# Norm 2 of a fused decoder block: transposes moved from TensorE to transposing transfers, and several transfers reordered or cut in pieces

### What does this kernel compute?

```python
h = rmsnorm(x, norm1_g) * (1.0 + sc1) + sh1          # sc, sh, gt: six vectors, silu(c) @ w_ada + b_ada
q, k, v, glu, gates = split(h @ w_in)
a  = rmsnorm(diff_attention(q, k, v)) @ w_o_attn     # 4 heads, causal, bucketed bias
cv = silu(layernorm(causal_conv31(glu))) @ w_o_conv + b_o_conv
y  = sigmoid(g_attn) * a + sigmoid(g_conv) * cv
x  = x + gt1 * (y @ w_out)
h2 = rmsnorm(x, norm2_g) * (1.0 + sc2) + sh2
fg, fu = split(h2 @ w_ffn_in)                        # 1024 -> 2 x 2816
x  = x + gt2 * ((silu(fg) * fu) @ w_ffn_out)
return rmsnorm(x, final_g)
```

### What was edited?

- Norm 2: ScalarE (not GpSimd) multiplies the tile by the factor into XSF. SyncE then transposes XSF by a transposing transfer straight into H2T, and ScalarE and VectorE apply scale and shift in place in H2T, one tile later in their lists than before. TensorE's transposes of norm 2 are gone, and so are their PSUM banks.
- `w_out` is loaded in four pieces, each behind one of the last four gate weights, not whole ahead of them.
- Each quarter of `w_ffn_out` is loaded in four pieces; in FF1 one piece goes out behind the weights of each of the groups 1 to 8, where a whole quarter went out behind group 3 and group 7.
- `w_o_attn` is issued at attention step 139, once the convolution's transfers of stage 3 have landed.
- Norm 1: ScalarE squares tiles two and three before it evicts pair 0, and then one tile further ahead than before; x of tile 2 is loaded before the last `w_ada` transfer of the start.

```diff
@@ -624,19 +625,6 @@
                                  start=(c == 0), stop=(c == 3))
                 I.then_inc(pe_gate.sem, pe_gate.up('c', f, m))
-            def norm2_tr(hf, t):
-                k = hf * 8 + t
-                pr = k // 2
-                if t % 2 == 0:
-                    claim(banks.ring('tr2', pr, 0), ac_ht, 2, pr)
-                    claim(banks.ring('tr2', pr, 1), dv_ht, 2, pr)
-                q.wait_ge(po_xs, po_xs.at(2, k))
-                for kc in range(8):
-                    pb = bank_bf(banks.place['tr2', pr, kc // 4]).rearrange("p (a b) -> p a b", b=256)
-                    I = e.transpose(out=pb[:, kc % 4, t % 2 * 128:(t % 2 + 1) * 128],
-                                    in_=XSF[t % 2][:, kc * 128:(kc + 1) * 128], identity=ident_b)
-                I.then_inc(pe_tr.sem, pe_tr.up(2, k))
-
             q.wait_ge(d_wout, d_wout.at())
             for t in range(NT):
...
@@ -648,8 +636,6 @@
                         I = e.matmul(bank(b), lhsT=YT[:, kc, t * 128:(t + 1) * 128],
                                      rhs=WOUT[:, kc, n * 512:(n + 1) * 512], start=(kc == 0), stop=(kc == 7))
                     I.then_inc(pe_wout.sem, pe_wout.up(t, n))
-                if 3 <= t <= 10:
-                    norm2_tr(0, t - 3)
             for hf in range(2):
...
@@ -689,11 +673,6 @@
                             I = e.matmul(bank(b)[:, 0:256], lhsT=ACTT[f][:, t * 128:(t + 1) * 128],
                                          rhs=WO[k % 2][:, f, :], start=(f == 0), stop=(f == NF - 1))
                         I.then_inc(pe_ff2.sem, pe_ff2.up(hf, nq, t))
-                        unit += 1
-                        if unit % 2 == 1 and nbg:
-                            t_ = nbg.pop(0)
-                            if t_ >= 2:
-                                norm2_tr(1, t_ - 2)
         @block.scalar
...
@@ -718,12 +697,13 @@
                                      bias=S1t[:, kc:kc + 1], scale=A1[:, kc:kc + 1])
                 I.then_inc(ac_ht.sem, ac_ht.up(1, pr))
-            square1(0)
-            square1(1)
+            for t in range(4):
+                square1(t)
             for pr in range(8):
                 norm1_ev(pr)
-                for t in (range(2, 5) if pr == 0 else range(2 * pr + 3, min(2 * pr + 5, NT))):
-                    square1(t)
+                if pr < 6:
+                    square1(2 * pr + 4)
+                    square1(2 * pr + 5)
             q.wait_ge(d_bias, d_bias.at())
             q.wait_ge(dv_set, dv_set.at('b31'))
             for h in range(NH):
...
@@ -818,29 +798,35 @@
                 e.activation(out=JNK, in_=X1[hf * 8 + t], func=AF.Square, scale=1.0 / 32,
                              accum_out=ssB[:, hf * 8 + t:hf * 8 + t + 1]).then_inc(ac_ss.sem, ac_ss.up(2, hf * 8 + t))
+            def norm2_xs(k):
+                q.wait_ge(po_rs, po_rs.at(2, k))
+                if k >= 2:
+                    q.wait_ge(d_tr[k % 2], d_tr[k % 2].at(k - 2))
+                e.activation(out=XSF[k % 2], in_=X1[k], func=AF.Identity,
+                             scale=rsB[:, k:k + 1]).then_inc(ac_xs.sem, ac_xs.up(k))
+
             def norm2_ev(hf, t):
                 if t % 2 == 0:
                     return
                 k = hf * 8 + t
                 pr = k // 2
-                q.wait_ge(pe_tr, pe_tr.at(2, k))
+                q.wait_ge(d_tr[0], d_tr[0].at(k - 1))
+                q.wait_ge(d_tr[1], d_tr[1].at(k))
                 q.wait_ge(dv_set, dv_set.at('A2'))
-                if hf:
-                    q.wait_ge(pe_ff1, pe_ff1.at(0, NF - 1, 1, 1))
-                else:
-                    q.wait_ge(pe_gate, pe_gate.at('c', 7, 3))
-                pb = bank_bf(at_bank('tr2', pr, 0)).rearrange("p (a b) -> p a b", b=256)
                 c0 = (t - 1) * 128
                 for kc in range(4):
-                    I = e.activation(out=H2T[:, kc, c0:c0 + 256], in_=pb[:, kc, :], func=AF.Identity,
+                    hp = H2T[:, kc, c0:c0 + 256]
+                    I = e.activation(out=hp, in_=hp, func=AF.Identity,
                                      bias=S2t[:, kc:kc + 1], scale=A2[:, kc:kc + 1])
                 I.then_inc(ac_ht.sem, ac_ht.up(2, pr))
             for t in range(NT):
                 if t < 8:
                     norm2_sq(0, t)
-                if 3 <= t <= 10:
-                    norm2_ev(0, t - 3)
+                if 1 <= t <= 8:
+                    norm2_xs(t - 1)
+                if 4 <= t <= 11:
+                    norm2_ev(0, t - 4)
             k = 0
             for hf in range(2):
...
@@ -870,8 +856,10 @@
                             t_ = nbg.pop(0)
                             if t_ < 8:
                                 norm2_sq(1, t_)
-                            if t_ >= 2:
-                                norm2_ev(1, t_ - 2)
+                            if 1 <= t_ <= 8:
+                                norm2_xs(8 + t_ - 1)
+                            if t_ >= 3:
+                                norm2_ev(1, t_ - 3)
         @block.vector
...
@@ -1147,14 +1135,13 @@
                     return
                 k = hf * 8 + t
                 pr = k // 2
-                q.wait_ge(pe_tr, pe_tr.at(2, k))
+                q.wait_ge(d_tr[0], d_tr[0].at(k - 1))
+                q.wait_ge(d_tr[1], d_tr[1].at(k))
                 q.wait_ge(dv_set, dv_set.at('A2'))
-                if hf:
-                    q.wait_ge(pe_ff1, pe_ff1.at(0, NF - 1, 1, 1))
-                pb = bank_bf(at_bank('tr2', pr, 1)).rearrange("p (a b) -> p a b", b=256)
                 c0 = (t - 1) * 128
                 for kc in range(4, 8):
-                    I = e.tensor_scalar(out=H2T[:, kc, c0:c0 + 256], in0=pb[:, kc - 4, :],
+                    hp = H2T[:, kc, c0:c0 + 256]
+                    I = e.tensor_scalar(out=hp, in0=hp,
                                         scalar1=A2[:, kc:kc + 1], scalar2=S2t[:, kc:kc + 1], op0=ALU.mult, op1=ALU.add)
                 I.then_inc(dv_ht.sem, dv_ht.up(2, pr))
...
@@ -1219,7 +1206,7 @@
                         e.tensor_tensor(out=wt, in0=bank(at_bank('ff2', hf, nq, t))[:, 0:256], in1=gt2bc[:, sl],
                                         op=ALU.mult).then_inc(dv_x2.sem, dv_x2.up('w', hf, nq, t))
                         q.wait_ge(dv_x2, dv_x2.n)
-                        q.wait_ge(po_xs, po_xs.at(2, tg_))
+                        q.wait_ge(ac_xs, ac_xs.at(tg_))
                         e.tensor_tensor(out=X1[tg_][:, sl], in0=X1[tg_][:, sl], in1=wt,
                                         op=ALU.add).then_inc(dv_x2.sem, dv_x2.up('x', hf, nq, t))
                         if nq == 3 and t >= 1:
...
@@ -1254,11 +1241,6 @@
             def norm2(k):
                 q.wait_ge(ac_ss, ac_ss.at(2, k))
                 rs(2, k, rsB, tvB, ssB[:, k:k + 1])
-                q.wait_ge(po_rs, po_rs.at(2, k))
-                if k >= 2:
-                    q.wait_ge(pe_tr, pe_tr.at(2, k - 2))
-                e.tensor_scalar(out=XSF[k % 2], in0=X1[k], scalar1=rsB[:, k:k + 1], scalar2=None,
-                                op0=ALU.mult).then_inc(po_xs.sem, po_xs.up(2, k))
             def norm3(k):
...
@@ -1368,9 +1350,10 @@
                     elif unit[0] == 'G' and unit[2:] == (3, 2):
                         if unit[1] + 2 < NH:
                             load_stage_w(unit[1] + 2)
-                        elif unit[1] == 3:
-                            q.wait_ge(pe_glu, pe_glu.at(3, 3, 2))
-                            e.dma_start(out=WOA, in_=woa3).then_inc(d_woa.sem, d_woa.up(by=16))
+                if g == 139:
+                    q.wait_ge(pe_glu, pe_glu.at(3, 3, 2))
+                    q.wait_ge(d_ug[1], d_ug[1].at(3))
+                    e.dma_start(out=WOA, in_=woa3).then_inc(d_woa.sem, d_woa.up(by=16))
                 if g in (113, 115, 117, 119):
                     load_wg((g - 113) // 2)
...
@@ -1379,9 +1362,10 @@
             for k in range(4, 12):
                 load_wg(k)
             q.wait_ge(pe_gate, pe_gate.at('a', 7, 3))
-            e.dma_start(out=WOUT, in_=wout3).then_inc(d_wout.sem, d_wout.up(by=16))
             for k in range(12, 16):
                 load_wg(k)
+                i = 2 * (k - 12)
+                e.dma_start(out=WOUT[:, i:i + 2, :], in_=wout3[:, i:i + 2, :]).then_inc(d_wout.sem, d_wout.up(by=16))
             def load_fw(k):
                 hf, g = k // 11, k % 11
...
@@ -1399,17 +1383,19 @@
                 e.dma_start(out=FW[s_][:, :, 256:512], in_=wfi3[:, :, DFF + g * 256:DFF + (g + 1) * 256]).then_inc(
                     d_fw[s_].sem, d_fw[s_].up(k, by=16))
-            def load_wo(k):
+            def load_wo(k, parts=range(4)):
                 hf, nq = k // 4, k % 4
                 s_ = k % 2
-                if k >= 2:
-                    k0 = k - 2
-                    q.wait_ge(pe_ff2, pe_ff2.at(k0 // 4, k0 % 4, 7))
-                else:
-                    q.wait_ge(pe_gate, pe_gate.at('c', 7, 3))
```

(49 more changed lines are left out.)

### Where does the old version spend its time?

One profiled execution on the slowest core, in us unless ns is written; L12 is line 12 of the kernel. 1 busy time (PEld: TensorE's weight loads), 2 busy tenths in 40 slices (PEclk: granted clock), 3 DMA queues, 4 the chain that ended last, 5 costly groups with the idle time before them and its releaser, 6 DMA issues.

```text
span 1142.0 us, 19449 instructions; the slowest of 8 cores (1119.0 to 1142.0 us)
## 1 busy us (share of the span) xinstructions
PE 1013.1 (89%) x6644; PEld 553.3 (48%) x6644; DVE 598.8 (52%) x1076; ACT 437.1 (38%) x867; POOL 312.5 (27%) x417
## 2 busy tenths in 40 slices
PE   0379998998998699998998999898999999999996
PEld 0244554454544344443444444343689644444885
DVE  5464547557354348755787744343434743333335
ACT  1362767767786335633433111111253211111121
POOL 0241526426246620011029011110184212110013
PEclk9999999999999899998999999899999999999998
DMA  8994140500142242599563069698067559592345
GB/s 284 288 187 38 24 71 2 73 22 2 38 48 29 56 56 38 67 195 256 128 185 37 1 90 139 100 139 115 1 77 101 148 74 125 75 125 37 42 62 148
DMA packets 124864, 106.22 MB, mean 93 GB/s; under 512 B 36960, under 2 KB 109920, under 8 KB 124768
## 3 DMA queue, kind: packets, MB, share of 16 engines
q0 software_dynamic: 104832, 48.24, 36.7%
q1 hardware_dynamic: 19936, 56.75, 16.3%
HBM read 140.62 MB, written 8.39 MB: 130 GB/s over the span
## 4 chain that ended last, share of the span: by engine, by line
PE 67%; DMA 11%; DVE 7%; issue 5%; POOL 4%; ACT 3%; SPq 2%; DVEq 0%; ACTq 0%; POOLq 0%
PE ps L689 12%; PE ps L670 12%; PE ps L674 12%; PE ps L473 4%; DMA mem<-w_ffn_in 4%; PE ps L466 4%; PE ps L561 4%; PE ps L528 4%; DMA mem<-w_in 3%; PE ps L608 3%; PE ps L506 3%; DMA mem<-w_adaT 2%; PE ps L481 2%; PE ps L588 2%; POOL mem L1260 2%
## 5 line engine op out<-in xcount | busy, mean ns | idle before, releaser
L670 PE MATMUL ps<-mem 128*128 128x512 bf16 x704 | 169.6, 385 | 12.6 <-DMA mem<-w_ffn_in 12.6
L758 ACT ACTIVATE mem<-ps 128x1024 bf16<-128x1024 f32 (+1 forms) x144 | 140.4, 975 | 86.2 <-PE ps L506 84.6
L674 PE MATMUL ps<-mem 128*128 128x512 bf16 x704 | 166.9, 380 | 0.0
L855 ACT ACTIVATE mem<-ps 128x512 f32<-128x512 f32 x88 | 52.5, 597 | 281.1 <-PE ps L670 281.1
L689 PE MATMUL ps<-mem 128*128 128x256 bf16 x1408 | 155.3, 273 | 2.1 <-DVE mem L1197 2.1
L689 PEld LDWEIGHTS ps<-mem 128*128 128x128 bf16 x1408 | 137.1, 98 | 19.0 <-issue 3.0
L1191 DVE SCALAR_TENSOR_TENSOR mem<-mem,ps 128x512 f32<-128x512 f32 x88 | 60.5, 687 | 157.2 <-ACT mem L855 157.2
L670 PEld LDWEIGHTS ps<-mem 128*128 128x128 bf16 x704 | 69.0, 99 | 98.4 <-issue 19.2
L674 PEld LDWEIGHTS ps<-mem 128*128 128x128 bf16 x704 | 69.0, 98 | 84.3 <-issue 1.9
L528 PEld LDWEIGHTS ps<-mem 128*128 128x128 bf16 x1088 | 73.0, 98 | 42.6 <-issue 12.8
L528 PE MATMUL ps<-mem 128*128 128x129 bf16 x1088 | 85.4, 221 | 6.6 <-DVE mem L989 5.2
(11 more groups left out here) (128 smaller groups left out, 1389.5 us busy)
## 6 DMA issues: line engine op xcount, KB each, us to landing
mem<-w_ffn_in POOLq DMA_DIRECT2D x44, 512.0 KB, 10.5
mem<-x SPq DMA_DIRECT2D x32, 512.0 KB, 12.6
mem<-w_adaT SPq DMA_DIRECT2D x32, 512.0 KB, 6.1
mem<-w_ffn_out POOLq DMA_DIRECT2D x8, 1408.0 KB, 17.1
mem<-w_adaT SPq DMA_DIRECT2D x8, 1024.0 KB, 17.3
mem<-w_in POOLq DMA_DIRECT2D x32, 256.0 KB, 9.2
out<-mem SPq DMA_DIRECT2D x64, 128.0 KB, 2.2
mem<-mem SPq DMA_DIRECT2D x32, 128.0 KB, 4.0
```

Of the source, the lines that this page charges most:

```text
L670: I = e.matmul(bank(ba), lhsT=w[:, kc, fi * 128:(fi + 1) * 128], rhs=H2T[:, kc, sl], start=(kc == 0), stop=(kc == 7))
L674: I = e.matmul(bank(bu), lhsT=w[:, kc, 256 + fi * 128:256 + (fi + 1) * 128], rhs=H2T[:, kc, sl], start=(kc == 0), stop=(kc == 7))
L758: e.activation(out=PT[g % 4][:, :, 0:n], in_=two_banks(g)[:, :, 0:n], func=AF.Exp, scale=0.125).then_inc(ac_p.sem, ac_p.up(g))
```

### What were the times without the change?

| what | value |
|---|---|
| median of 3 runs | 1139.9 us (1139.11 to 1141.45) |
| the profiled execution's own time | 1143.53 us |
| its span on the slowest core (core 0) | 1142.0 us |
| spans of all 8 cores | 1119.0 to 1142.0 us |
| TensorE busy | 1013.1 us, 89% of the span |
| VectorE busy | 598.8 us, 52% |
| ScalarE busy | 437.1 us, 38% |
| GpSimd busy | 312.5 us, 27% |
| eight matmuls 128x512 in FF1, as a rule | 1.73 us |
| the first eight after the wait that ends at 722 us | 3.57 us |
| convolution's SBUF-to-SBUF transfers (128 KB), issue to landing, median | 4.0 us |
| the last of them in stage 3, issued at 368.44 us | 9.32 us |
| quarter of `w_ffn_out` (1408 KB), issue to landing, median | 17.1 us |
| `w_out` (2048 KB), issue to landing | 30.4 us |
| VectorE in the `w_out` stage, each of four operations a tile | 0.69 us, one every 0.8 us |
| VectorE's eviction of norm 2, four blocks of a pair of tiles | 1.36 us |
| start of the first and end of the last matmul of the `w_out` stage | 580.9 and 646.6 us |

### What was predicted before the run?

TensorE was taken to bound the kernel, so its own work and waits count. The terms 9 + 13 + 5 + 5 + 4 - 2 = 34 us took 1139.9 to 1106 us, range 1089 to 1125.

### What happened to the run time?

Faster: a run takes 3.6% less time than it did.

The changed kernel takes 1098.7 us (median of 4 runs, 1097.3 to 1100.3) where the kernel before takes 1139.5 us (4 runs): a ratio of 0.964, 95% interval 0.9621 to 0.9658, or 40.8 us less. The profiled execution took 1099.2 us, and its slowest core (core 5) spans 1097.7 us. The spans of the eight cores now lie within 6 us (1091.8 to 1097.7), where they lay within 23 us.

A forecast was written before the change was run, and what follows sets the result against it.

The forecast's parts named there:

- FF1 waits behind whole quarters of `w_ffn_out`: FF1: most of the 12.6 us wait for w_ffn_in goes, 13 us gained with the slower matmuls included.
- The `w_out` stage gives back 9 us of transposes and of waiting: w_out stage, 65.7 us for 55.2 us of its own matmuls: norm 2's transposes and waits for GpSimd's multiply give 9 us.
- VectorE just keeps up with 3.45 us a tile: w_out stage: VectorE, at about 3.2 us a tile plus four evictions, just keeps up with 3.45 us a tile.
- The gate weights no longer queue behind `w_out`: Gates: their weights no longer queue behind w_out, which gains 5 us of the 5.7 us wait.
- The convolution's transfer no longer shares the engines with `w_o_attn`: Convolution's transfers: landing falls from 9.32 us toward the median of 4.0, gaining 5 us of the 9.1 us wait.
- Norm 1, one tile further ahead: Norm 1: squares taken one tile earlier shorten its serial loop, gaining 4 us.
- FF2 of half 0 loses 2 us: FF2 of half 0: a new wait of 5 to 9 us eats the 4.9 us of transposes saved; together -2 us.
- It could still end slower if a transposing transfer takes over 10 us beside the weight loads: Norm 2's 16 transfers would hold VectorE, ScalarE and PSUM banks: 80 us in all, to 1186 us; slower: chance 0.05.

### Why was the prediction right, and where its parts were off?

Forecast were 1106 us (1089 to 1125) and a gain of 34 us; measured were 1098.7 us and 40.8 us. The direction and most of the mechanisms held. **The main cause of the outcome is that TensorE, which bounds this kernel, lost most of its waits in five stages: in three (FF1, the convolution gates, attention) because urgent transfers no longer stand behind large ones or share the engines with them, in the `w_out` stage because the transposes left its list, and in norm 1 because the squares run further ahead and one tile of x is loaded sooner.** On the slowest cores the largest are FF1 (15.4 us with both halves) and the `w_out` stage (10.3 us); as a mean over the eight cores `w_out` comes first (10.3 us) and FF1 of half 0 gives 7.0 us. By the slowest of cores 0 to 3, all of the change but norm 2 took 29.8 us off and norm 2 alone took 10.5 us off: together 40.3 of the 42.2 us of the whole.

- *FF1 waits behind whole quarters of `w_ffn_out`; forecast 13 us.* Measured 13.9 us in half 0 and 1.5 us in half 1 on the slowest cores. For the slower matmuls the forecast set 3.57 us of busy time against 1.73 us from start to start; from start to start the eight took 3.37 us. With the quarters loaded whole again, and nothing else, FF1 of half 0 took up to 171.0 us where it takes 154.9 to 156.7, and the kernel 13.7 us more. This part is also what drew the cores together: before, FF1 of half 0 took 155.8 us on one core and 170.6 us on another.
- *The `w_out` stage gives back 9 us of transposes and of waiting.* Measured 10.3 us, in the kernel with norm 2 alone too. The forecast held that VectorE just keeps up with 3.45 us a tile; its own figures make 56.6 us for 55.2 (16 tiles of 3.2 us and four evictions of 1.36 us), but TensorE had no idle time in the stage. It was right to count transposes and waits together, and a split of the two would have misled: with the multiply moved to ScalarE but the transposes left on TensorE, the stage took 66.8 us, not less than the 65.6 us of before.
- *The gate weights no longer queue behind `w_out`; forecast 5 us.* This term was too small: the stage gave 8.0 us. The wait was 5.7 us, and I left out the matmuls behind it, which ran slower: 61.7 us for the gate matmuls before, 60.0 us now, and 32.9 and 32.4 us for those of `w_o_conv` between them. I had counted this effect for FF1 and not here.
- *The convolution's transfer no longer shares the engines with `w_o_attn`; forecast 5 us.* Measured 5.6 us on the slowest cores and 7.6 us as a mean of eight; the wait fell from 9.1 to 2.3 us, and the last of these transfers landed in 3.5 us, not 9.3. With `w_o_attn` issued early again the wait was 8.6 us.
- *Norm 1, one tile further ahead; forecast 4 us.* This term was too small as well: 6.0 us, plus 0.7 us ahead of it, which is less than the cores differ there (50.1 to 51.8 us). I estimated it without laying out the loop: TensorE waited for VectorE's scaled tiles nine times before (15.5 us beyond the longest wait) and waits twice now (8.0 us beyond the longest).
- *FF2 of half 0 loses 2 us, since a new wait of 5 to 9 us for the last quarter of `w_ffn_out` eats what the transposes leave.* This was right in its mechanism and in its size: +1.9 us on the slowest cores, +1.0 us as a mean of eight, and a wait of 4.8 to 6.8 us on all eight cores, which ended each time 0.25 us after that quarter had landed. The matmuls behind it, 21.45 us where 19.39 is the rule, were not in the forecast. Nor was one link of the chain: GpSimd issues that quarter behind the last tile's norm, which stood behind slow transposing transfers. With the loads of `w_ffn_in` for the next half moved behind the norms, the wait fell to a mean of 1.5 us and the stage from 84.6 to 78.8 us.
- *It could still end slower if a transposing transfer takes over 10 us beside the weight loads: VectorE and ScalarE would then hold the PSUM banks for 5 us or more a tile.* The condition was met in one stage and the price was wrong. In FF2 of half 0 six of the eight transfers took 9.4 to 11.4 us on the slowest core, and VectorE stood for them three times, 18.4 us in all. TensorE ran through the first two of these without a pause, and the bank that it needed next had been read before the third, so it never waited for a bank there.

On the slowest cores of the two profiled executions the five gains came to 10.3 + 15.4 + 8.0 + 5.6 + 6.7 = 46.0 us where 36 were forecast; norm 1 and the gates make 5.7 us of the 10 that the forecast lacked. FF2 of half 0 gave 1.9 us back.

The page "Advanced Engine Details and Errata" of the Trainium skill, section "X-Bar Transpose (TRN2)", says that transposing transfers are as fast as regular ones and expects 350 to 400 GB/s of them. By that figure 256 KB would move in about 0.7 us, an estimate from that page. Here they landed in 2.7 us at best and in 9.4 to 11.4 us beside the weight loads of FF2, so the measured times decide. That a load beside it slows a transfer is not peculiar to the transposing ones: the convolution's plain transfers of 128 KB took 3.0 to 3.5 us after the change, and 9.3 to 10.4 us before it, beside the load of `w_o_attn`.

### What carries over to other kernels?

Read a queue as a list: a large transfer that is not urgent, issued ahead of a small one that is, can make the bounding engine wait, and here cutting it in pieces behind the urgent ones cost only issue time. Work that depends on another engine's chain was paid for in waits here, with either of two engines in that chain, so try taking it out of the bounding engine's list before speeding up the chain. When work moves onto the DMA engines, look at what else is on them in that very stretch, and follow their latency through the lists of the engines: here it delayed the issue of the next weights. When the profile names two different engines for the same wait on different cores, look for the one event that precedes the restart by the same time on all of them.

### What did the runs show of the hardware?

- A transposing transfer of 256 KB (128 x 1024 bf16, SBUF to SBUF) lands in 2.7 to 2.8 us on free DMA engines and in 9 to 12 us beside casting weight loads that fill them (on core 5 the DMA share was 0.19 from 600 to 616 us, and 1.25 from 792 to 836 us). The 16 of them added 16,896 packets to the hardware queue (19,936 to 36,832) and 4.19 MB, so 1056 packets of about 248 bytes each:

```profile
q1 hardware_dynamic: 36832, 60.94, 19.8%
...
mem<-mem SPq DMA_TRANSPOSE x16, 7.9
```

- A wait of TensorE of 3 us was enough for slower matmuls behind it. With the transposes left on TensorE and the multiply on ScalarE, sixteen matmuls behind such a wait took 5.30 us where 3.62 us is the rule. The mean granted clock was 0.72 from 587 to 593 us and 1.00 in the next 4 us (start us, us, engine line):

```profile
576.25 3.62 PE L648 MATMUL ps<-mem 128*128 128x512 bf16 x16
...
587.18 5.30 PE L648 MATMUL ps<-mem 128*128 128x512 bf16 x16 [2.96 <-ACT mem L843]
```

- Four issues of a cut transfer hold GpSimd for 3.5 us, where one issue of the whole takes 1.45 us. With norm 2's multiply left on GpSimd, FF2 of half 0 took a mean of 86.8 us, where it took 83.6 us before.
